# A new order of work at the end of the first attention

### Which function is being tuned?

```python
def multiscale_pool(u, pool_w, pool_scale):
    # group g: trailing mean over POOL_WINDOWS[g] frames minus the frame
    ...
    y = jnp.einsum('bsgc,gcd->bsgd', d, pool_w.astype(jnp.float32)).reshape(B, S, D_POOL)
    return (y * pool_scale.astype(jnp.float32)).astype(u.dtype)

def chunked_attention(q, k, v, q_gain, k_gain, rel_bias):
    # 8 heads of 64; a chunk of 64 sees itself and the 8 chunks before it
    ...
        s = jnp.where(valid[None, None], s, NEG_INF)
        p = jax.nn.softmax(s, axis=-1)
        return jnp.einsum('bhqk,bkhd->bqhd', p.astype(vb.dtype), vb)

def hybrid_mixer(h, w_in, q_gain, k_gain, rel_bias, pool_w, pool_scale, w_out):
    ...
    a = chunked_attention(q, k, v, q_gain, k_gain, rel_bias)
    p = multiscale_pool(u, pool_w, pool_scale)
    return jnp.concatenate([a, p], axis=-1) @ w_out
```

### Which lines change?

The loop over units ends two units earlier, and the work of those two turns is written out. The last pair's value products (`a_weigh_cols`) are made first for query tiles 0 to 2, and later for query tile 3. The four pooled products go to banks 3 to 6 and stand between the other products: one ahead of the first value products, two behind the spread of the sums, one last. ScalarE's and VectorE's evictions and pair parts are put in another order. The side tile `u_tile(2)` is evicted in turn 8, ahead of a pooled part and a weight split, in place of the start of turn 9. `plain_keys` takes a range of query tiles.

```diff
@@ -286,15 +286,18 @@
 
         plain = over[2][:, 8:13, :].rearrange("p a b -> p (a b)").rearrange("p (b n) -> p b n", n=P)
 
+        def pool_bank(j):
+            return bank[3 + j]
+
         def plain_unit(c, q):
 
             first, step = (15 - 5 * q, 6) if c else (q + 1, 5)
             return plain[:, first:first + step * q + 1:step, :]
 
-        def plain_keys(c, k):
-
-            first = 5 * (3 - k) if c else 6 * k + 1
-            return plain[:, first:first + TT - k, :].rearrange("p b n -> p (b n)")
+        def plain_keys(c, k, q0=None, q1=TT):
+
+            first = (5 * (3 - k) if c else 6 * k + 1) - k
+            return plain[:, first + (k if q0 is None else q0):first + q1, :].rearrange("p b n -> p (b n)")
 
         mv_plain = over[2][:].rearrange("p a b -> p (a b)")[:, 0:TT * MH * MV].rearrange("p (k h c) -> p k h c", k=TT, h=MH)
 
@@ -789,12 +792,11 @@
                 act.wait_ge(a_normed, p + 1)
                 act.copy(part[1][:, p, :], a_full[:, p % 2, :]).then_inc(a_ohi, 1)
 
-            for w in range(2 * HEADS + 2):
+            for w in range(2 * HEADS):
                 p, q = divmod(w, TT)
                 for c in range(2):
-                    if w < 2 * HEADS:
-                        a_expo(2 * w + c)
-                    if c == 0 and 1 <= w <= 2 * HEADS:
+                    a_expo(2 * w + c)
+                    if c == 0 and w >= 1:
                         a_turned_even(w - 1)
                 if w < 2:
                     toeplitz(w + 2)
@@ -804,21 +806,29 @@
                         toeplitz(2 * p + q + 2)
                 if w >= 5 and q == 1:
                     a_spread_copy(p - 1)
-                if w >= 10 and q == 2:
-                    a_pair_hi(p - 2)
+                if w == 10:
+                    a_pair_hi(0)
                 if w in (5, 8, 12):
                     pooled_hi((5, 8, 12).index(w))
                 if w in (1, 4, 8, 12):
                     split_hi(BLK["u"] + (1, 4, 8, 12).index(w) + AHEAD)
-            pooled_hi(3)
-            a_pair_hi(2)
-            a_pair_hi(3)
-            split_hi(BLK["poolw"] + AHEAD)
-            for j in range(4):
+            def pool_out_hi(j):
+
                 g = 3 - j
                 act.wait_ge(acc_ready, RES["poolw"] + j + 1)
-                act.activation(part[1][:, 4 + j, :], bank[(RES["poolw"] + j) % BANKS][:], ACT.Identity,
-                               scale=pool_gain[:, g:g + 1]).then_inc(ev_hi, 1)
+                act.activation(part[1][:, 4 + j, :], pool_bank(j)[:], ACT.Identity, scale=pool_gain[:, g:g + 1]).then_inc(ev_hi, 1)
+
+            pooled_hi(3)
+            a_pair_hi(1)
+            pool_out_hi(0)
+            a_turned_even(2 * HEADS - 1)
+            a_spread_copy(3)
+            a_pair_hi(2)
+            pool_out_hi(1)
+            pool_out_hi(2)
+            split_hi(BLK["poolw"] + AHEAD)
+            pool_out_hi(3)
+            a_pair_hi(3)
             for n in range(DT):
                 split_hi(BLK["out1"] + n + AHEAD)
                 act.wait_ge(acc_free, RES["out1"] + n + 1)
@@ -1340,36 +1350,47 @@
             for s_ in range(4):
                 link(dve.memset(bias[:, s_, 0:256], 0.0))
                 link(dve.memset(bias[0:64, s_, 448:512], BIG))
-            for w in range(2 * HEADS + 2):
+            for w in range(2 * HEADS):
                 p, q = divmod(w, TT)
-                if w in (4, 9, 14):
+                if w in (4, 14):
                     u_tile(w // 5 + 1, bank[3])
                 if w >= 5 and q == 1:
                     a_invert(p - 1)
-                if w < 2 * HEADS:
-                    a_min_of(2 * w)
-                    a_min_of(2 * w + 1)
-                if 1 <= w <= 2 * HEADS:
+                a_min_of(2 * w)
+                a_min_of(2 * w + 1)
+                if w >= 1:
                     a_turned_odd(w - 1)
+                if w == 8:
+                    u_tile(2, bank[3])
                 if w >= 9 and q == 1:
                     a_norm(p - 2)
-                if w >= 10 and q == 2:
-                    a_pair_lo(p - 2)
+                if w == 10:
+                    a_pair_lo(0)
                 if w in (5, 8, 12):
                     pooled_lo((5, 8, 12).index(w))
                 if w in (1, 4, 8, 12):
                     split_lo(BLK["u"] + (1, 4, 8, 12).index(w) + AHEAD)
+            def pool_out_lo(j):
+
+                g = 3 - j
+                dve.wait_ge(acc_ready, RES["poolw"] + j + 1)
+                dve.wait_ge(ev_hi, 3 + j + 1)
+                dve.scalar_tensor_tensor(part[1][:, 12 + j, :], pool_bank(j)[:], pool_gain[:, g:g + 1], part[1][:, 4 + j, :].bitcast(F32),
+                                         ALU.mult, ALU.subtract).then_inc(acc_free, 1)
+
+            a_norm(2)
+            a_invert(3)
+            pooled_lo(3)
+            a_pair_lo(1)
+            a_turned_odd(2 * HEADS - 1)
+            pool_out_lo(0)
+            a_pair_lo(2)
+            pool_out_lo(1)
+            pool_out_lo(2)
             a_norm(3)
-            pooled_lo(3)
-            a_pair_lo(2)
+            split_lo(BLK["poolw"] + AHEAD)
+            pool_out_lo(3)
             a_pair_lo(3)
-            split_lo(BLK["poolw"] + AHEAD)
-            for j in range(4):
-                g = 3 - j
-                acc = result(RES["poolw"] + j)
-                dve.wait_ge(ev_hi, 3 + j + 1)
-                dve.scalar_tensor_tensor(part[1][:, 12 + j, :], acc[:], pool_gain[:, g:g + 1], part[1][:, 4 + j, :].bitcast(F32),
-                                         ALU.mult, ALU.subtract).then_inc(acc_free, 1)
             for n in range(DT):
                 acc = result(RES["out1"] + n)
                 dve.tensor_tensor(x[:, n, :], acc[:], x[:, n, :], ALU.add).then_inc(acc_free, 1)
@@ -2037,6 +2058,34 @@
                     pe.matmul(bank[p % 2][64 * c:64 * (c + 1), k * P:], over[2][:, k, P * p + 64 * c:P * p + 64 * (c + 1)],
                               plain_keys(c, k), start=k == 0, stop=k == TT - 1).then_inc(a_weighed, 1)
 
+            def a_weigh_cols(p, q0, q1):
+
+                pe.wait_ge(a_thi, 4 * p + q1)
+                pe.wait_ge(a_tlo, 4 * p + q1)
+                if q0 == 0:
+                    pe.wait_ge(a_normed, p - 1)
+                for k in range(q1):
+                    for c in range(2):
+                        mm = pe.matmul(bank[p % 2][64 * c:64 * (c + 1), max(k, q0) * P:q1 * P],
+                                       over[2][:, k, P * p + 64 * c:P * p + 64 * (c + 1)], plain_keys(c, k, max(k, q0), q1),
+                                       start=k == 0, stop=k == q1 - 1)
+                        if q1 == TT:
+                            mm.then_inc(a_weighed, 1)
+
+            def pool_product(j):
+
+                g = 3 - j
+                if j == 0:
+                    block_ready(pe, BLK["poolw"])
+                    pe.wait_ge(acc_free, RES["poolw"])
+                elif j < 3:
+                    pe.wait_ge(a_biased, 4 * HEADS - 2 + j)
+                else:
+                    pe.wait_ge(a_thi, 2 * HEADS)
+                pe.wait_ge(pd_lo, j + 1)
+                hi, lo = w_tiles(BLK["poolw"])
+                finish(split3(pe, pool_bank(j)[:], hi[:, g, :], lo[:, g, :], part[1][:, 4 + j, :], part[1][:, 12 + j, :], True, True, j == 0))
+
             def a_turn(w):
 
                 q = w % TT
@@ -2090,34 +2139,31 @@
             for h in range(2):
                 a_bias(h)
             pe.wait_ge(qk_lo, 8)
-            fill = (2, 2, 2, 2, 2, 2, 2, 1, 1, 2, 2, 1, 1, 2, 0, 0, 0, 0)
-            for w in range(2 * HEADS + 2):
+            fill = (2, 2, 2, 2, 2, 2, 2, 1, 1, 2, 2, 1, 1, 2, 0, 0)
+            for w in range(2 * HEADS):
                 p, q = divmod(w, TT)
-                if w < 2 * HEADS:
-                    a_scores(w)
+                a_scores(w)
                 if w >= 5:
-                    for k in range((w - 5) % TT, TT if w == 2 * HEADS + 1 else (w - 5) % TT + 1):
-                        a_weigh((w - 5) // TT, k)
-                if 1 <= w <= 2 * HEADS:
+                    a_weigh((w - 5) // TT, (w - 5) % TT)
+                if w >= 1:
                     a_turn(w - 1)
                 if q >= 2 and 2 * p + q < HEADS:
                     a_bias(2 * p + q)
                 side_steps("u", DT + sum(fill[:w]), DT + sum(fill[:w + 1]), x_in1)
                 if w >= 5 and q == 1:
                     a_spread_sums(p - 1)
-            block_ready(pe, BLK["poolw"])
-            hi, lo = w_tiles(BLK["poolw"])
-            for j in range(4):
-                g = 3 - j
-                free_bank(pe, RES["poolw"] + j)
-                pe.wait_ge(pd_lo, j + 1)
-                if j < 2:
-                    pe.wait_ge(a_normed, 3 + j)
-                if j == 2:
-                    pe.wait_ge(a_spread_out, 4)
-                finish(split3(pe, bank[(RES["poolw"] + j) % BANKS][:], hi[:, g, :], lo[:, g, :], part[1][:, 4 + j, :],
```

(12 more changed lines are left out.)

### Where does the old version spend its time?

How to read it: one execution, slowest core, us unless ns; L and a number is a source line. 1 busy time by engine, 2 the same in 40 slices (tenths; PEclk the granted TensorE clock), 3 DMA queues, 4 the chain that set the end, 5 groups by cost and what they waited for, 6 DMA issues and landing times.

```text
span 1573.0 us, 19156 instructions
## 1 busy us (share of the span) xinstructions
PE 1542.8 (98%) x7150; PEld 1247.6 (79%) x7150; DVE 744.6 (47%) x1076; ACT 569.5 (36%) x933; POOL 79.8 (5%) x66
## 2 busy tenths in 40 slices
PE   8999999999999899999999999999999999999998
PEld 7888888877876688888888878766788888888886
DVE  5444432456365564444323474575554643234434
ACT  6222312235146443222212273255644433124322
POOL 0000000002013110000000051100000000000000
PEclk9999999999999999999999999999999999999999
DMA  6333343333221233333333343321132332233322
GB/s 191 96 93 94 94 107 93 94 107 114 81 67 41 58 103 99 102 93 93 96 103 95 93 108 91 112 65 52 57 125 77 94 93 94 94 97 98 100 94 94
DMA packets 246025, 147.65 MB, mean 94 GB/s; under 512 B 17472, under 2 KB 230096, under 8 KB 245840
## 3 DMA queue, kind: packets, MB, share of 16 engines
q1 hardware_dynamic: 232896, 141.58, 30.5%
q10 hardware_dynamic: 13072, 5.31, 1.4%
HBM read 142.66 MB, written 4.21 MB: 93 GB/s over the span
## 4 chain that ended last, share of the span: by engine, by line
PE 92%; DVE 3%; ACT 2%; issue 1%; DMA 1%; POOL 0%; SPq 0%; DVEq 0%; ACTq 0%; POOLq 0%
PE bank L345 29%; PE bank L348 28%; PE bank L349 28%; DVE w_low L1110 1%; PE bank L2235 1%; ACT w_high L591 1%; PE bank L2050 1%; PE bank L2037 1%; PE bank L2351 0%; PE bank L2348 0%; PE bank L2181 0%; PE bank L2140 0%; DMA region_f<-in_x 0%; DMA w_raw<-in_w_out 0%; PE bank L1955 0%
## 5 line engine op out<-in xcount | busy, mean ns | idle before, releaser
L345 PE MATMUL bank<-region,w_high 128*128 128x512 f32 (+2 forms) x1492 | 586.9, 393 | 6.5 <-DVE w_low L1110 1.9
L349 PE MATMUL bank<-region,w_low 128*128 128x512 f32 (+2 forms) x1492 | 579.8, 389 | 0.0
L348 PE MATMUL bank<-region,w_high 128*128 128x512 f32 (+2 forms) x1492 | 579.6, 388 | 0.0
L1110 DVE TENSOR_TENSOR w_low<-w_raw,w_high 128x1024 fp32r<-128x1024 f32 (+1 forms) x259 | 334.6, 1299 | 150.0 <-ACT w_high L591 146.2
L591 ACT CAST w_high<-w_raw 128x1024 fp32r<-128x1024 f32 (+1 forms) x259 | 265.6, 1027 | 265.0 <-DMA w_raw<-in_ffn_w_down 107.3
L345 PEld LDWEIGHTS bank<-region,w_high 128*128 128x128 f32 (+1 forms) x1492 | 279.9, 188 | 70.6 <-DVE w_low L1110 6.8
L349 PEld LDWEIGHTS bank<-region,w_low 128*128 128x128 f32 (+1 forms) x1492 | 279.8, 188 | 60.1
L348 PEld LDWEIGHTS bank<-region,w_high 128*128 128x128 f32 (+1 forms) x1492 | 280.1, 188 | 56.5
L345 PE MATMUL bank<-w_high,region 128*128 128x512 f32 x416 | 165.1, 397 | 2.5 <-DVE w_low L1110 1.5
L349 PE MATMUL bank<-w_high,region 128*128 128x512 f32 x416 | 162.9, 392 | 0.0
L348 PE MATMUL bank<-w_low,region 128*128 128x512 f32 x416 | 162.5, 391 | 0.0
(11 more groups left out here) (259 smaller groups left out, 1130.4 us busy)
## 6 DMA issues: line engine op xcount, KB each, us to landing
w_raw<-in_ffn_w_down SPq DMA_DIRECT2D x48, 512.0 KB, 4.0
w_raw<-in_ffn_w_gate SPq DMA_DIRECT2D x44, 512.0 KB, 3.8
w_raw<-in_ffn_w_up SPq DMA_DIRECT2D x44, 512.0 KB, 3.8
w_raw<-in_w_in SPq DMA_DIRECT2D x40, 512.0 KB, 3.9
w_raw<-in_w_up SPq DMA_DIRECT2D x32, 512.0 KB, 4.0
w_raw<-in_w_down SPq DMA_DIRECT2D x32, 512.0 KB, 3.3
w_raw<-in_w_out SPq DMA_DIRECT2D x16, 512.0 KB, 3.8
region_f<-in_x SPq DMA_DIRECT2D x4, 512.0 KB, 7.2
```

What stands on the lines that cost most here:

```text
L345: mm = pe.matmul(out, a_hi, b_hi, start=start, stop=False)
L348: pe.matmul(out, a_hi, b_lo, start=False, stop=False)
L349: return pe.matmul(out, a_lo, b_hi, start=False, stop=stop)
L1110: last = dve.tensor_tensor(piece(w_low[b % RING]), piece(w_raw[b % RING]), piece(w_high[b % RING]).bitcast(F32), ALU.subtract)
```

### How long did it take before?

| | |
|---|---|
| time, median of 3 runs | 1574.64 us (1574.46 to 1576.36) |
| the profiled execution's own time | 1575.12 us |
| its span | 1573.0 us |
| PE busy | 1542.8 us, 98% of the span |
| DVE busy | 744.6 us, 47% |
| ACT busy | 569.5 us, 36% |
| PE's share of the chain that ended last | 92% |
| PE busy between 515 and 535 us | 4.75, 3.06, 4.34 and 3.65 of 5 us each |

### Did it help?

The edit hardly moved the run time (-0.25%).

| | before | changed |
|---|---|---|
| median of 8 runs | 1577.29 us (1574.46 to 1580.14) | 1572.22 us (1570.51 to 1573.12) |
| ratio | | 0.9975, 95% interval 0.9964 to 0.9987 |
| profiled execution, its span | 1573.0 us | 1569.8 us |
| matmuls in the span | 7150 | 7162 |

By the ratio the changed kernel is 0.25% faster, between 0.13% and 0.36%: 3.9 us of 1577.29. The two medians stand 5.07 us apart, which is inside that interval (2.0 to 5.7 us).

A forecast was written before the change was run, and what follows sets the result against it. The prediction took TensorE, busy 98% of the span, as the bound: 4.2 + 0.5 - 0.3 - 0.7 = 3.7 us saved, giving 1570.9 us, range 1569.5 to 1573.0.

The forecast's parts named there:

- the five waits of before: TensorE's four waits at the end of the first attention, 4.2 us, and one for a side tile near 498 us, 0.5 us.
- TensorE bounds the kernel, and only its waits can be shortened; all four go: End of the first attention: TensorE, busy 98%, loses four waits, 4.2 us, as independent work stands in front of each.
- the first wait: Before the last unit's transposes, for ScalarE's eviction of transposed weights: 1.4 us, to be filled by a pooled product.
- the pair part moved out of the last unit: Last unit of the first attention: moving the first pair part out frees VectorE for the minimum earlier; no size given.
- the wait at the projection: Before the output projection, for VectorE's first pooled eviction: 1.3 us, to go with two more pooled products ahead of it.
- The last pair's values start with three query tiles, and that helps to fill.: Last pair's value products start with three transposed query tiles, helping remove the waits; 14 matmuls instead of 8 cost 0.3 us.
- The four waits are 4.2 us, the side tile's 0.5.: End of the first attention: waits of 1.4, 0.8, 0.7 and 1.3 us go; near 498 us the side tile's 0.5 us too.
- the second pooled product: TensorE waits 0.7 us before this product for the normalised last pair; the wait was to go.
- the other two waits: Before the last unit's transposes, 1.4 us, and the last pair's value products, 0.8 us, both for ScalarE's eviction of transposed weights.
- A new wait of 0.7 us for the fourth pooled eviction, behind the normalisation and a weight split.: Projection, after three of its eight steps: TensorE waits 0.7 us for VectorE's eviction, behind normalisation and a 1.23 us weight split.
- The prediction's 3.7 us: Total saving at the end of the first attention and the projection: 4.2 + 0.5 - 0.3 - 0.7 us.
- The saving persists, as what follows is TensorE at full load.: After the changed part: TensorE runs at full load with weights fetched ahead, so the 3.7 us saved persists.

### Where the prediction was wrong, and where it was right

**The main cause.** The change made the kernel 0.25% faster (ratio 0.9975, 0.9964 to 0.9987) because TensorE hardly stands idle any more at the end of the first attention. In the stretch from a bias product near 488 us to VectorE's first addition of the output projection, in one profiled execution of each, the kernel before took 49.83 us and the changed one 45.24 us, 4.59 us less, and the five waits of before, 4.72 us by their rows, are gone from the list of TensorE's waits. The largest part is the place of the four pooled products. With them behind the value products and the value products in one piece, the other parts of the change kept, the stretch was 47.28 us; with them between the other products, and the first pooled eviction earlier with them, it was 44.47 us, 2.81 us less. That has two halves: about 1.2 us are waits ahead of the projection's fourth pooled group, now filled, and 1.4 us are the wait at that group itself (1.65 us from start to start, for 0.23), which went because VectorE's pooled evictions come earlier. The parts, in one order of adding them:

| part | worth | shown by |
|---|---|---|
| side tile's eviction one place earlier | 0.76 us | the kernel before with the two small moves alone: 48.02 us for 49.83, this part read at its own rows |
| pair part out of the last unit | 1.05 us | the rest of that difference |
| free banks, spread ahead of the values, new list order | 0.74 us | 48.02 to 47.28 us, all of it together |
| pooled products between the others, values in one piece | 2.81 us | 47.28 to 44.47 us |
| value products split by query tiles | -0.77 us | 44.47 to 45.24 us |

The last two prices hold in this order alone. In the other order the split saves 0.98 us (47.28 to 46.30) and the place of the pooled products then 1.06 us (46.30 to 45.24).

**"TensorE bounds the kernel, and only its waits can be shortened; all four go."** Right. But the reason given, independent work in front of each wait, is not the only one. For the first wait, the pair part moved out of the last unit alone brought it from 1.36 to 0.33 us; the prediction named that move and gave it no number. Whether a pooled product would have covered the whole wait without that move was not run. For the wait at the projection it was also the earlier evictions, as above.

**"The last pair's values start with three query tiles, and that helps to fill."** This step missed. The sum charged the split only for its extra matmuls, 0.3 us (2.46 for 2.18 us, so 0.28, was right), and counted it as one of the fillers. With the pooled products in the same gaps there was nothing left for it to fill: with the value products back in one piece the kernel had no wait at all and a stretch 0.77 us shorter. 0.28 us of that are the matmuls; most of the rest is the stop at the projection's fourth pooled group, which then fell away.

**"The four waits are 4.2 us, the side tile's 0.5."** Right in kind, sized too small. The rows give the idle time between modelled ends. A wait also breaks the overlap of neighbouring matmuls, which start 0.23 us apart but last 0.39 us in their rows. Where the neighbours were of the same kind it can be read: the side tile's wait of 0.52 us cost 0.76; at the second pooled product a row of 0.66 us stands for 0.90 (start to start 1.05 us, then 0.31, where 0.23 is usual for each); at the projection 1.35 stands for 1.58 (1.73, then 0.31). That is 0.7 us more than 4.72. For the other two waits, 1.36 and 0.83 us, the neighbours were of different kinds, and the excess is not known.

**"A new wait of 0.7 us for the fourth pooled eviction, behind the normalisation and a weight split."** Right in its place and cause, sized too large: the wait is there, at the projection's fourth pooled group, and with that weight split moved behind the eviction the stretch fell by 0.46 us.

**The sum.** With the measured sizes it is 4.72 + 0.71 - 0.28 - 0.46 = 4.69 us, against 4.59 measured in the stretch; the 0.1 us between them is open. The prediction's 3.7 us is 0.9 us below the stretch. That it is close to the 3.9 us of the whole kernel confirms nothing: that interval (2.0 to 5.7 us) takes in both, and the medians are 5.07 us apart.

**"1570.9 us, range 1569.5 to 1573.0."** This is the step that failed. The time is 3.7 us below 1574.64 us, the median of the three runs known then, as if that were the kernel's level, with 2.1 us of room above. Over eight runs the kernel before had 1577.29 us, 2.65 us more and over two thirds of the forecast saving; the measured ratio times 1577.29 gives 1573.35 us, above the range. The changed kernel's own median, 1572.22 us, lies inside, which is luck: a base too low and a saving sized too small offset each other.

The base could not be had from three runs. Four of the eight took 1574.46 to 1576.36 us and four 1578.22 to 1580.14 us, and the first three were all of the lower kind. In two later comparisons the kernel before had 1575.2 (29 runs) and 1574.96 (19 runs). Of those 29, the eight of 1577.34 us and more had a mean granted TensorE clock of 0.994 to 0.996, the 21 others, up to 1576.74 us, 0.997 or 0.998. So the longer executions go with a lower clock; why one execution gets it and another not is open.

**"The saving persists, as what follows is TensorE at full load."** Nothing in the runs speaks against it. From the projection's first addition to the end of the span it is 1035.58 us before and 1034.71 us changed, 0.9 us the other way from a loss. A difference of that size cannot be told from scatter: in the other six kernels, with the same code there, it was 1034.6 to 1037.1 us. The unchanged code ahead of the stretch scatters too, and there the trace shows with what. In the four kernels where the granted clock fell at some time between 434 and 440 us the stretch starts at 487.59 to 488.26 us, in the four where it fell between 442 and 452 us at 488.86 to 490.00 us.

### What carries over to other kernels?

When several independent pieces could fill the same wait, try them one at a time: after the pooled products filled the gaps, the split of the value products was only cost (0.77 us). Before freeing a resource that one wait names, look at the engine that releases the next wait: when the pooled products only got banks 3 to 6, a wait of 0.7 us went and the next one, on VectorE's list, grew by 0.8. And price a wait of TensorE from start to start of its neighbours, not by the idle time in its row; three short ones of 0.52 to 1.35 us cost here about 0.24 us more. Where parts are worth under 0.1% of the run, read them in a fixed stretch of the trace, and look at the granted clock there first. And take the base of a forecast from more than three runs where the saving is 0.2%.

The Trainium skill advises, in "Perfetto Trace Analysis", section "Matmuls", to rotate independent matmul groups through different PSUM banks so that evictions overlap. No run here speaks against it, but banks 3 to 6 for the pooled products, with the lists otherwise nearly as before, gained nothing (42.29 us from the stretch's start to the projection's first matmul either way).

### What was not expected of the hardware?

One kernel was the kernel before with the side tile's eviction and the pair part moved and the pooled products in banks 3 to 6. In it TensorE stood still for 2.17 us ahead of the projection. Then the granted clock fell to a mean of 0.57 between 532 and 536 us, the matmuls started 0.43 in place of 0.23 us apart (1.2 in place of 2.4 GHz), and the first column block took 7.38 us (532.00 to 539.38) in place of 5.73 us. So removing one short wait and lengthening another made the profiled stretch 1.65 us longer. Waits of 1.37 us at the same place left the clock at 1.00.

That the long wait is the cause is likely, but not shown, since the clock also falls elsewhere. Each of the eight traces has at least two more such drops. In the kernel before, one stands at 435 us with TensorE busy in every row ahead of it (first a row of the timeline, then the windows view of PE):

```profile
431.91 2.78 PE L1955 MATMUL bank<-const,head_sq 128*128 128x2 f32 x24
432.00:434.00 2.00, 2.00 (x21) 1.00 0.00 0
434.00:436.00 2.00, 2.00 (x13) 0.93 0.00 0
436.00:438.00 2.00, 2.00 (x7) 0.50 0.83 237
438.00:440.00 2.00, 2.00 (x8) 0.72 0.09 26
```

Ahead of it stand 24 products only two columns wide. The changed kernel has the same 24 products (433.36 us) and no drop behind them: its clock stays at 1.00 to 444 us and falls between 444 and 450 us, behind waits of 1.56 and 1.38 us. So the same code meets the drop in one execution and not in another.

Nor does it seem that every execution of the kernel with banks 3 to 6 loses these 1.65 us. The profiled one is among the four slowest of its ten (1576.26 to 1576.64 us, mean clock 0.995), and the other six took 1573.07 to 1574.76 us at 0.996 to 0.998. Its ratio of 0.9997 (0.9988 to 1.0007) beside 0.9992 (0.9982 to 1.0001) for the kernel without the free banks does not settle it.
